# An encoder block on eight cores: opening in four phases, gated-convolution groups in thirds, another ending

**Trace summary.** How to read it: one execution, slowest core, us unless ns; L and a number is a source line. 1 busy time by engine, 2 the same in 40 slices (tenths; PEclk the granted TensorE clock), 3 DMA queues, 4 the chain that set the end, 5 groups by cost and what they waited for, 6 DMA issues and landing times.

```text
span 1139.5 us, 15328 instructions; the slowest of 8 cores (1137.9 to 1139.5 us)
## 1 busy us (share of the span) xinstructions
PE 1124.8 (99%) x5498; PEld 518.9 (46%) x5498; DVE 521.3 (46%) x737; ACT 264.0 (23%) x426; POOL 140.1 (12%) x257
## 2 busy tenths in 40 slices
PE   7999999999999999999999999999999999999997
PEld 3444444444444444444444444444444444444444
DVE  1664555322248434412567545642222764342347
ACT  1223422211124333100012343221111333320000
POOL 4211200000011010200120121000000101000000
PEclk9999999999999999999999999999999999999999
DMA  9994775345566574764367538555443728444312
GB/s 136 170 176 122 133 136 108 62 72 84 93 98 105 96 119 81 110 115 74 74 120 150 117 87 171 107 84 83 73 68 52 114 38 131 82 81 78 58 55 110
DMA packets 48073, 114.54 MB, mean 101 GB/s; under 512 B 20608, under 2 KB 21120, under 8 KB 47488
## 3 DMA queue, kind: packets, MB, share of 16 engines
q0 software_dynamic: 25056, 88.36, 48.0%
q1 hardware_dynamic: 22944, 25.21, 8.2%
HBM read 189.33 MB, written 8.39 MB: 174 GB/s over the span
## 4 chain that ended last, share of the span: by engine, by line
PE 97%; DMA 1%; DVE 1%; POOL 0%; issue 0%; DVEq 0%; POOLq 0%
PE ps L264 97%; DMA regR<-xT 1%; DVE regQ L905 0%; POOL ring L147 0%; POOL regR L147 0%; DVE st L924 0%; DVE regQ L922 0%; DVE regQ L910 0%; DVEq L1001 0%; DVE st L926 0%; DVE st L908 0%; DVEq L133 0%; POOLq L151 0%
## 5 line engine op out<-in xcount | busy, mean ns | idle before, releaser
L264 PE MATMUL ps<-regR,ring 128*128 128x512 bf16 x2944 | 656.0, 379 | 4.5 <-DMA regR<-xT 4.4
L264 PEld LDWEIGHTS ps<-regR,ring 128*128 128x128 bf16 x2944 | 286.3, 98 | 342.4 <-issue 8.8
L264 PE MATMUL ps<-ring,regP 128*128 128x512 bf16 (+1 forms) x1056 | 221.4, 373 | 0.0
L147 POOL DMA_DIRECT2D ring<-wblk x144 | 77.2, 541 | 705.5 <-PE ps L264 702.5
L264 PEld LDWEIGHTS ps<-ring,regP 128*128 128x128 bf16 x1056 | 103.3, 98 | 118.0
L264 PE MATMUL ps<-regP,ring 128*128 128x512 bf16 x640 | 144.0, 379 | 0.0
L872 DVE TENSOR_TENSOR regP<-t 128x512 bf16<-128x512 f32 x128 | 87.6, 692 | 116.4 <-ACT t L871 116.4
L749 DVE TENSOR_TENSOR t<-ps,t 128x512 f32<-128x512 f32 x64 | 44.1, 691 | 180.3 <-ACT t L747 180.1
L871 ACT ACTIVATE t<-ps 128x512 f32<-128x512 f32 x128 | 75.9, 597 | 135.9 <-PE ps L264 129.3
L264 PEld LDWEIGHTS ps<-regP,ring 128*128 128x128 bf16 x640 | 62.6, 98 | 75.5
L747 ACT ACTIVATE t<-ps,colv 128x512 f32<-128x512 f32 x64 | 43.8, 687 | 189.7 <-PE ps L264 189.7
(11 more groups left out here) (68 smaller groups left out, 528.3 us busy)
## 6 DMA issues: line engine op xcount, KB each, us to landing
ring<-wblk POOLq DMA_DIRECT2D x128, 512.0 KB, 7.3
bigW<-wbig POOLq DMA_DIRECT2D x4, 2048.0 KB, 21.9
regQ<-x SPq DMA_DIRECT2D x16, 512.0 KB, 4.5
y<-regQ SPq DMA_DIRECT2D x15, 512.0 KB, 2.6
ring<-wblk POOLq DMA_DIRECT2D x16, 384.0 KB, 8.4
regR<-xT POOLq DMA_DIRECT2D x12, 256.0 KB, 11.8
ring<-wfirst POOLq DMA_DIRECT2D x6, 256.0 KB, 16.0
regR<-xT POOLq DMA_DIRECT2D x2, 512.0 KB, 15.9
```

Source lines behind the costliest of these rows:

```text
L147: self.items.append(lambda e, out=out, in_=in_, sem=sem: e.dma_start(out=out, in_=in_, transpose=transpose).then_inc(sem, 16))
L264: return lambda e: e.matmul(out, lhsT=l, rhs=r, start=st, stop=sp_)
```

**Old kernel.**

| quantity | before |
|---|---|
| median of 3 runs (lowest to highest) | 1142.14 us (1141.11 to 1242.17) |
| the profiled execution, its own time | 1142.08 us |
| its span, slowest core | 1139.5 us |
| spans of the 8 cores | 1137.9 to 1139.5 us |
| mean granted TensorE clock of a core | 0.995 to 0.999 |
| PE (TensorE matmul) busy | 1124.8 us, 99% |
| DVE (VectorE) / ACT (ScalarE) / POOL (GpSimd) busy | 521.3 / 264.0 / 140.1 us |
| chain that ended last | PE 97%, DMA 1%, DVE 1% |
| DMA moved | 114.54 MB, mean 101 GB/s; 136 to 176 GB/s in the first two slices of 28 us |

**Task.**

```python
p = jnp.einsum('bsd,dn->bsn', x, w_in[l])                   # (B, S, N_PROJ)
...
a = b_a * _centred_depthwise_conv(c_a * h_a, conv_w[l])     # (B, S, W_A)
bb = _spatial_gate(jax.nn.gelu(u_b), jax.nn.gelu(v_b), v_norm_g[l], v_norm_b[l],
                   w_s[l], b_s[l])                          # (B, S, W_B)
y_a = jnp.einsum('bsc,cd->bsd', a, w_pa[l])
y_b = jnp.einsum('bsc,cd->bsd', bb, w_pb[l])
mix = jnp.einsum('bsd,de->bse', g_a * y_a + g_b * y_b, w_o[l])
x = _layernorm(ALPHA * x + mix, ln1_g[l], ln1_b[l])
hid = jnp.square(jax.nn.relu(jnp.einsum('bsd,df->bsf', x, w_ff1[l])))
ffn = jnp.einsum('bsf,fd->bsd', hid, w_ff2[l])
x = _layernorm(ALPHA * x + ffn, ln2_g[l], ln2_b[l])
```

**Modification.**

- x arrives with two halo columns appended to each row (1,026 columns), and the separate halo input is gone. In channel groups 4 to 11 of the first super-tile and all 12 of the second, C and H are computed in three parts of 342 columns, where the first super-tile had halves and woven halo matmuls, and the second had halves.
- The opening has four phases: chunks 0 and 1 of the first set, 0 to 3 of the second, 2 to 7 of the first, 4 to 7 of the second. Each set's first phase goes out as partial sums (`spill`) and is added back (`collect`). Loads are reordered and cut finer, and the B projections of the four groups run in the order 0 to 3.
- In the second super-tile's F2, seven chunks of weights instead of six are left to the tile-by-tile part of the second half, one instead of two in the first half; each tile's LayerNorm ends right behind its statistics. The stores are waited for one by one.

```diff
+TW = 1040
+TH = T + 2
...
-LB_END = 6
+LB_END = 7
+LB_LAST = 1
...
-PIECES = ((0, 1), (1, 1), (2, 1), (3, 1), (4, 2), (6, 1), (7, 1))
-W_PIECES = (((0, 1), (1, 1), (2, 1), (3, 1), (4, 2), (6, 2)), ((0, 2), (2, 2), (4, 2), (6, 2)))
-SPLIT = 3
+PIECES = tuple((k, 1) for k in range(8))
+W_PIECES = (tuple((k, 1) for k in range(8)), ((0, 1), (1, 1), (2, 1), (3, 1), (4, 2), (6, 2)))
...
+    xT_d = nc.dram_tensor("xT", [ST * 1024, TH], F32, kind="ExternalInput").ap()
...
+        regR = sb("regR", [128, 8, TW], BF16)
...
-            DMA(pool, xT[:, k0:k0 + n, :].rearrange("p k n -> p (k n)"), xT_d[r0:r0 + n * 128, :].rearrange("(p k) n -> p (k n)", k=n), xT_sem[c], writes=wr)
+            DMA(pool, xT[:, k0:k0 + n, 0:TH], xT_d[r0:r0 + n * 128, :].rearrange("(p k) n -> p k n", k=n), xT_sem[c], writes=wr)
...
-            for kind, *a in (("w", 0, 0), ("x", 0), ("w", 0, 1), ("x", 1), ("w", 0, 2), ("x", 2), ("w", 1, 0), ("w", 1, 1), ("x", 3),
-                             ("w", 1, 2), ("x", 4), ("w", 1, 3), ("x", 5), ("x", 6), ("w", 0, 3), ("w", 0, 4), ("w", 0, 5)):
+            for kind, *a in (("w", 0, 0), ("x", 0), ("w", 0, 1), ("x", 1), ("w", 1, 0), ("w", 1, 1), ("x", 2), ("w", 1, 2), ("x", 3), ("w", 1, 3),
+                             ("w", 0, 2), ("w", 0, 3), ("x", 4), ("w", 0, 4), ("x", 5), ("w", 0, 5), ("x", 6), ("w", 0, 6), ("x", 7), ("w", 0, 7),
+                             ("w", 1, 4), ("w", 1, 5)):
...
-        def conv(st, ca, hc, cv):
+        def conv(ca, hc, cv):
+            OP(act, lambda e: e.activation(out=hc.t[:, 0:1], in_=hc.t[:, 1026:1027], func=AF.Copy),
+               reads=[hc.H[2]], writes=[hc.H[3]])
             OP(act, lambda e: e.activation(out=cv.t[:, 0:1024], in_=hc.t[:, 1:1025], func=AF.Identity, scale=colv[:, CV_CW1 + ca:CV_CW1 + ca + 1]),
-               reads=[hc.H[0], hc.H[1], hc.B, colvB], writes=[cv.B])
-            OP(act, lambda e: e.activation(out=hc.t[:, 0:1026:1025], in_=hx[:, ca, 2 * st:2 * st + 2], func=AF.Copy),
-               reads=[hxB[ca]], writes=[hc.H[2]])
+               reads=hc.H[0:3] + [hc.B, colvB], writes=[cv.B])
...
-        def halo_out(ca, bx):
-            OP(act, lambda e: e.activation(out=hy[:, ca, :], in_=ps[:, bx, 0:8], func=AF.Copy), reads=[bankB[bx]], writes=[hyB[ca]])
-            OP(dve, lambda e: e.tensor_tensor(out=hx[:, ca, :], in0=hy[:, ca, 0:4], in1=hy[:, ca, 4:8], op=ALU.mult), reads=[hyB[ca]], writes=[hxB[ca]])
-
-        def ch_out(bc, bh, half, hc):
-            o = 1 + half * 512
-            OP(act, lambda e: e.activation(out=hc.t[:, o:o + 512], in_=ps[:, bc, :], func=AF.Copy), reads=[bankB[bc]], writes=[hc.H[half]])
-            OP(dve, lambda e: e.tensor_tensor(out=hc.t[:, o:o + 512], in0=ps[:, bh, :], in1=hc.t[:, o:o + 512], op=ALU.mult),
-               reads=[bankB[bh], hc.H[half]], writes=[hc.H[half]])
+        def halo_out(ca, bx, hc):
+            OP(act, lambda e: e.activation(out=hy[:, ca, :], in_=ps[:, bx, 0:4], func=AF.Copy), reads=[bankB[bx]], writes=[hyB[ca]])
+            OP(dve, lambda e: e.tensor_tensor(out=hc.t[:, 1025:1027], in0=hy[:, ca, 0:2], in1=hy[:, ca, 2:4], op=ALU.mult), reads=[hyB[ca]], writes=[hc.H[2]])
+
+        def ch_out(bc, bh, i, hc, n=512):
+            o = 1 + i * n
+            OP(act, lambda e: e.activation(out=hc.t[:, o:o + n], in_=ps[:, bc, 0:n], func=AF.Copy), reads=[bankB[bc]], writes=[hc.H[i]])
+            OP(dve, lambda e: e.tensor_tensor(out=hc.t[:, o:o + n], in0=ps[:, bh, 0:n], in1=hc.t[:, o:o + n], op=ALU.mult),
+               reads=[bankB[bh], hc.H[i]], writes=[hc.H[i]])
...
         def xh_mm(bx, o, W, cols, kc):
-            return mm(ps[:, bx, o:o + 4], W[:, kc % 4, cols], xhT[:, kc * 4:kc * 4 + 4], kc == 0, kc == 7)
+            return mm(ps[:, bx, o:o + 2], W[:, kc % 4, cols], xT[:, kc, T:TH], kc == 0, kc == 7)
...
+
+            def spill(s, gi):
+                j, half, kind = groups[gi]
+                if kind:
+                    i = 4 * s + 2 * j + half
+                    OP(dve, lambda e: e.tensor_copy(out=par[i], in_=ps[:, gi, :]), reads=[bankB[gi]], writes=[parB[i]])
+                else:
+                    hc = hcs[2 * s + j]
+                    OP(act, lambda e: e.activation(out=hc.t[:, 1 + half * 512:513 + half * 512], in_=ps[:, gi, :], func=AF.Copy), reads=[bankB[gi]], writes=[hc.H[half]])
+
+            def collect(s, gi):
+                j, half, kind = groups[gi]
+                i = 4 * s + 2 * j + half
+                hc = hcs[2 * s + j]
+                c = hc.t[:, 1 + half * 512:513 + half * 512]
+                if kind:
+                    OP(dve, lambda e: e.tensor_tensor(out=par[i], in0=ps[:, gi, :], in1=par[i], op=ALU.add), reads=[bankB[gi], parB[i]], writes=[parB[i]])
+                    OP(pool, lambda e: e.tensor_tensor(out=c, in0=c, in1=par[i], op=ALU.mult), reads=[parB[i], hc.H[half]], writes=[hc.H[half]])
+                else:
+                    OP(dve, lambda e: e.tensor_tensor(out=c, in0=ps[:, gi, :], in1=c, op=ALU.add), reads=[bankB[gi], hc.H[half]], writes=[hc.H[half]])
...
-            for kc in range(SPLIT - 1):
+            def halos(ca, bx):
+                W, j = sets[ca // 2], ca % 2
+                return [xh_mm(bx, 2 * kind, W[kc // 4], slice(kind * 256 + j * 128, kind * 256 + (j + 1) * 128), kc) for kind in range(2) for kc in range(8)]
+
+            def weave(fns, extra):
+                out = []
+                for f in fns:
+                    out.append(f)
+                    out += extra[:2]
+                    del extra[:2]
+                return out
+
+            def rank1(s, kc, wp, first, last):
                 fns = []
                 for gi in range(8):
-                    fns += part(0, gi, [kc], 0, SPLIT - 1)
-                PEG(fns, reads=[w0B[0][kc], xTB[kc]], writes=bankB)
+                    fns += part(s, gi, [kc], first, last)
+                PEG(fns, reads=[w0B[s][wp], xTB[kc]], writes=bankB)
+
+            rank1(0, 0, 0, 0, 1)
             for gi in range(8):
-                PEG(part(0, gi, [SPLIT - 1], 0, SPLIT - 1), reads=[w0B[0][SPLIT - 1], xTB[SPLIT - 1]], writes=[bankB[gi]])
-                if gi % 2 == 0:
-                    OP(act, lambda e, gi=gi: e.activation(out=par[gi], in_=ps[:, gi, :], func=AF.Copy), reads=[bankB[gi]], writes=[parB[gi]])
-                else:
-                    OP(dve, lambda e, gi=gi: e.tensor_copy(out=par[gi], in_=ps[:, gi, :]), reads=[bankB[gi]], writes=[parB[gi]])
+                PEG(part(0, gi, [1], 0, 1), reads=[w0B[0][1], xTB[1]], writes=[bankB[gi]])
+                spill(0, gi)
             for gi in range(8):
-                PEG(part(1, gi, [0, 1], 0, 7), reads=[w0B[1][0], xTB[0], xTB[1]], writes=[bankB[gi]])
-            for kc, wp, xp in ((2, 1, 2), (3, 1, 3), (4, 2, 4), (5, 2, 4), (6, 3, 5)):
-                fns = []
-                for gi in range(8):
-                    fns += part(1, gi, [kc], 0, 7)
-                PEG(fns, reads=[w0B[1][wp], xTB[xp]], writes=bankB)
+                PEG(part(1, gi, [0], 0, 3), reads=[w0B[1][0], xTB[0]], writes=[bankB[gi]])
+            for kc in (1, 2):
+                rank1(1, kc, kc, 0, 3)
             for gi in range(8):
-                j, half, kind = groups[gi]
-                PEG(part(1, gi, [7], 0, 7), reads=[w0B[1][3], xTB[6]], writes=[bankB[gi]])
-                if kind:
-                    ch_out(gi - 1, gi, half, hcs[2 + j])
+                PEG(part(1, gi, [3], 0, 3), reads=[w0B[1][3], xTB[3]], writes=[bankB[gi]])
+                spill(1, gi)
             for gi in range(8):
-                PEG(part(0, gi, [3, 4, 5], SPLIT, 7), reads=[w0B[0][3], w0B[0][4]] + xTB[3:5], writes=[bankB[gi]])
-            for gi in range(8):
-                j, half, kind = groups[gi]
-                PEG(part(0, gi, [6, 7], SPLIT, 7), reads=[w0B[0][5]] + xTB[5:], writes=[bankB[gi]])
-                hc = hcs[j]
-                o = 1 + half * 512
-                if kind:
-                    OP(dve, lambda e, gi=gi: e.tensor_tensor(out=par[gi], in0=ps[:, gi, :], in1=par[gi], op=ALU.add),
-                       reads=[bankB[gi], parB[gi]], writes=[parB[gi]])
-                    OP(pool, lambda e, gi=gi, hc=hc, o=o: e.tensor_tensor(out=hc.t[:, o:o + 512], in0=hc.t[:, o:o + 512], in1=par[gi], op=ALU.mult),
-                       reads=[parB[gi], hc.H[half]], writes=[hc.H[half]])
-                else:
-                    OP(dve, lambda e, gi=gi, hc=hc, o=o: e.tensor_tensor(out=hc.t[:, o:o + 512], in0=ps[:, gi, :], in1=par[gi], op=ALU.add),
-                       reads=[bankB[gi], parB[gi]], writes=[hc.H[half]])
+                PEG(part(0, gi, [2], 2, 7), reads=[w0B[0][2], xTB[2]], writes=[bankB[gi]])
+            for kc in (3, 4, 5, 6):
+                rank1(0, kc, kc, 2, 7)
+            for gi in (2, 3, 0, 1, 4, 5, 6, 7):
+                PEG(part(0, gi, [7], 2, 7), reads=[w0B[0][7], xTB[7]], writes=[bankB[gi]])
+                collect(0, gi)
+            for gi in (2, 3, 0, 1):
```

(116 more changed lines are left out.)

3 lines of the change are left out of this document (removed).

**After the run.** The kernel needs nearly the same time, 0.28% more.

The changed kernel takes 1145.63 us (median) against 1142.14 us: ratio 1.0028, 95% interval 1.002 to 1.0037, so it is slower by about 0.3%. The forecast was 1137.5 us.

The account below looks back on a forecast made before the run. TensorE was taken to bound the kernel: 1142.1 - 2.6 (halos, thirds) - 1.5 (opening) + 0.5 (VectorE waits) - 1.1 (ending) = 1137.4 us. Predicted 1137.5 us, range 1133.5 to 1142.

Parts of the forecast that it names:

- What bounds the opening: Whole kernel: TensorE, busy 99% of the span, bounds it; only its work, its opening idle time and the tail count.
- The opening: First four channel groups: going to the second set after two chunks gets more work from loaded x, 1.5 us less.
- contrary case: Opening: eight more PSUM adds and longer x rows put it behind, TensorE waits some 6 us near 55 us; 1143.5 us.
- VectorE's waits: Opening: more VectorE adds could hold PSUM banks, 0.5 us of new waits allowed.
- Halos and thirds: Removing 128 halo matmuls in the first super-tile saves 3.4 us, thirds cost 0.8 us over 20 groups; net 2.6 less.
- the tail: Ending: seven chunks per tile and no lag remove VectorE's backlog; one quarter's drain, about 1.1 us, leaves the tail.

**Why the prediction was wrong.**

The main cause: the opening is bounded by what its loads have delivered, and the change delayed the load that counts. That load is the B weights of channel group 4, the first to reuse a slot of the weight ring. This block lands at 61.2 us before the change and at 65.7 us after it, mean of the cores. The next place that both kernels share, the start of 16 f32 matmuls on a constant matrix at the end of channel group 6, moves with it, from 103.9 to 108.4 us. On the four slowest cores of the changed kernel (0, 3, 5 and 7) these matmuls start 41.7 to 41.8 us after the block has landed. Timeline of PE after, core 7, where it lands at 68.59 us:

```profile
110.28 1.95 PE L263 MATMUL ps<-regQ,ones 128*128 128x128 f32 x16
```

On the other four cores it is 42.9 to 44.8 us, for there TensorE comes later still, behind a new wait of 2.49 us for VectorE and a stretch at the lower clock. With the delays taken back (setup loads issued later, x in rows of 1,024 columns, VectorE's wait shortened) and the four phases kept, the block lands at 62.3 us, the constant matmuls start at 104.0 us, 41.7 us behind the landing on each of the eight cores, and the kernel takes 1142.0 us, the time of before. Timeline of PE in that kernel, core 5, where the block lands at 63.53 us:

```profile
105.22 1.95 PE L265 MATMUL ps<-regQ,ones 128*128 128x128 f32 x16
```

**What bounds the opening: this step failed.** The prediction said that TensorE's work and waits alone count, since it is busy 99% of the span. That share is a mean over 1,140 us. From 4 to 80 us the DMA engines are busy as well (a share of 0.98 or more in each of four stretches, on every core of both kernels), and already in the kernel before TensorE starts on the block only 0.1 to 1.2 us after it has landed. The prediction took TensorE's waits before 24 us for the opening's loss and asked only whether the new order fills them. Where TensorE does get ahead, it just stands for the block: with one convolution tap left out in the first four groups TensorE waited 4.66 us for it on the slowest core, went on at 69.43 us where the block had landed at 69.3, and the kernel took 1146.9 us. Issuing the block earlier did not help either: with the opening of before and rows of 1,024 columns it is issued at 48.4 us and lands at 61.9, with the four phases and all delays taken back it is issued at 43.2 us and lands at 62.3.

**The opening, forecast 1.5 us shorter.** The order itself gave about what was forecast: TensorE is done with the first four groups at 55.7 us in the changed kernel (the mean of the cores, by SyncE's wait for it), and at 56.9 us when that kernel has the opening of before. But the kernel before is done with them at 54.4 us, and the way to the constant matmuls was 4.4 us longer. Two delays of the loads are measured.
- Rows of 1,026 columns. With the opening of before, x in such rows gave 151.8 GB/s from 4 to 30 us and a ratio of 0.9999 to the kernel before; in rows of 1,024 columns, with the halo columns loaded apart, it gave 158.4 GB/s and 0.9988, 1.3 us less. The intervals of the two ratios overlap, but the block lands earlier too, at 61.9 us instead of 63.3, and TensorE is done with the first four groups at 54.8 us instead of 56.9. The prediction gave the longer rows no price in its sum, and named them only in its contrary case. The Trainium skill ("DMA: Bandwidth & Descriptors", section "How a descriptor splits into AXI transactions") says that a descriptor is split into transactions of 256 bytes with a leftover one for the remainder, and that one which doesn't start on a 256-byte boundary also fetches the unused bytes ahead of its start. Read as one descriptor, a float32 row of 4,104 bytes has a remainder of 8. The rate measured here agrees in direction; the split itself no run shows, nor whether the cost lies on the side that is read or the side that is written.
- Setup loads set free earlier. The new order of the channel groups frees two buffers early, so two loads of 512 KB start at 55.8 us instead of 58.9, mean of the cores, while the block is still on its way. Issued one group later, they let the block land at 63.6 us instead of 65.7. The Trainium skill (the same page, section "Queues, rings and completion order") says that a DMA engine takes turns between the queue rows that have work; the 2.0 us agree with it in direction.

Smaller pieces of the weights are not a cause: with larger pieces the rate stayed at 152.0 GB/s and the time at 1145.7 us, as in the changed kernel.

**VectorE's waits, allowed at 0.5 us.** The prediction priced the added adds, and not the chain. In the changed opening ScalarE's scaling waits for halo columns that it doesn't read there, VectorE stands idle for 0.84 us per group, and TensorE waits 2.49 us for a PSUM bank, on all eight cores. On five of them the granted clock falls to 0.50 behind that wait, the 1.2 GHz level. The 64 matmuls that follow (48 thirds, which are the matmuls of 342 columns, and 16 of 512 columns) take 12.26 us on core 1, where the clock fell, and 10.58 us on core 0, where it didn't and one of the 64 was not recorded. Timeline of PE of the changed kernel, core 0:

```profile
65.41 10.58 PE L263 MATMUL ps<-regR,ring 128*128 128x342 bf16 x63 [2.48 <-DVE regP L502]
```

and core 1:

```profile
61.12 12.26 PE L263 MATMUL ps<-regR,ring 128*128 128x342 bf16 x64 [2.49 <-DVE regP L502]
```

This wait and the block's late landing hide each other. Scaling early alone took the wait for VectorE away and gave 1147.4 us: on seven cores TensorE then stood 2.9 to 4.7 us for the block, the granted clock fell to 0.50 behind that, and the constant matmuls started 43.0 to 44.5 us after the landing and not 41.7. Later setup loads alone brought the block earlier, the wait for VectorE stayed, and the kernel took 1145.2 us. Both together gave 1142.9 us, 2.8 us below the changed kernel.

**Halos and thirds, forecast 2.6 us less; the tail, 1.1 us less.** The tail was right: it fell from 8.3 to 7.1 us. The halos were right in kind, where TensorE is the bound. Between the landing of the block and the constant matmuls the removed matmuls brought 0.7 us: in the kernel before, a core that waited for the block (core 1) starts the constant matmuls 42.4 us after its landing, against 41.7. From there to the first matmuls of the first super-tile's output projection they brought 1.7 us (221.47 to 219.77 us, core 0). The thirds cost 0.7 us over the twelve groups of the second super-tile, 0.06 each where the prediction allowed 0.04. What was removed ahead of the block bought nothing. With the old opening and rows of 1,024 columns the time is 1140.9 us, ratio 0.9988 (0.9978 to 0.9998), the only kernel here that is faster than before.

**The contrary case** (adds from PSUM and longer rows put the opening behind, TensorE waits some 6 us for banks near 55 us, 1143.5 us) named the longer rows and a wait for banks. The wait was 2.5 us, between 58 and 66 us, and came from the order of ScalarE's work rather than from the adds. The setup loads and the block it did not name, and its time, 2.1 us short, lay outside the range.

**Open.** The four phases with everything taken back gave 0.9998 (0.9988 to 1.0008) and the old opening with rows of 1,024 columns 0.9988 (0.9978 to 0.9998). The intervals overlap, so whether the four phases cost anything of their own isn't settled. Of the block's 4.5 us delay the setup loads account for 1.7 to 2.0 and the rows for 1.3 to 1.8; the rest, about 1 us, was not traced. Why the clock fell on some cores only was not tried.

**What to carry to other kernels.**

Read what bounds a kernel from the stretch that a change touches, and follow the loads to the first one that must wait for a freed slot: if it lands just when it is needed, matmuls removed ahead of it buy nothing. Before reordering work, ask which transfers the freed buffers will start and what they will share the DMA engines with. A wait that is taken away may only uncover the next one, so test two suspected causes together as well as alone.

**What the runs showed of the hardware.**

Two columns more per row of x (4,104 bytes read for 4,096) lowered the rate of the opening's loads from 158.4 to 151.8 GB/s, 4%, for 0.2% more bytes. A 342-column matmul nearly kept the pace of its columns: all twelve groups of the second super-tile together grew only about 0.7 us by their thirds (805.03 to 805.71 us from the first matmuls of the first super-tile's output projection to the last matmul, core 0).

With the DMA engines busy all the time, the B weights of channel group 4, issued 5.2 us earlier by the four phases than by the opening of before (43.2 us instead of 48.4, both with rows of 1,024 columns), landed no earlier (62.3 us instead of 61.9). After the same wait of 2.49 us the granted clock fell to 0.50 on five of the eight cores and stayed at full speed on three.
